# The five RMS norms' 1/sqrt: from GpSimd's power with one Newton step to a bit trick with three Newton steps on VectorE

## The diff under test

GpSimd's `root` (two adds and a power with exponent -0.5 for each norm and token tile) goes, with its events and columns. VectorE's `rstd`, which made one Newton step, now waits for the sums of squares itself, adds them up with EPS, makes a first guess by shifting the bits and subtracting from a magic number, and does three Newton steps. The order of VectorE's program around `rstd` stays.

```diff
             def rstd(l, ti):
                 k = slice(ti, ti + 1)
                 y = NR[l][:, k]
-                h, z = (x[:, k] for x in (rs_h, rs_z))
-                dve.wait_ge(*MEAN.of(l, ti))
-                ts(h, NSE[l][:, k], -16.0, None, ALU.mult).then_inc(*dve.tick())
+                i, h, z, e, v = (x[:, k] for x in (rs_i, rs_h, rs_z, rs_e, rs_v))
+                inv = 1.0 / 1024
+                if l == 0:
+                    dve.wait_ge(*SUMSQ.of(0, ti))
+                    ts(v, NSS[0][:, k], inv, EPS, ALU.mult, ALU.add).then_inc(*dve.tick())
+                else:
+                    dve.wait_ge(*SUMSQ.of(l, ti, 0))
+                    ts(e, NSS[l][:, k], inv, EPS, ALU.mult, ALU.add).then_inc(*dve.tick())
+                    dve.wait_ge(*dve.prev)
+                    dve.wait_ge(*SUMSQ.of(l, ti, 1))
+                    ts(v, NSS[l][:, 2 + ti:3 + ti], inv, e, ALU.mult, ALU.add).then_inc(*dve.tick())
                 dve.wait_ge(*dve.prev)
-                dve.wait_ge(*ROOT.of(l, ti))
-                stt(z, y, h, y, ALU.mult, ALU.mult).then_inc(*dve.tick())
-                dve.wait_ge(*dve.prev)
-                stt(y, z, 48.0, y, ALU.add, ALU.mult).then_inc(*dve.mark(RSTD, l, ti))
+                ts(i.bitcast(I32), v.bitcast(I32), 1, None, ALU.logical_shift_right).then_inc(*dve.tick())
+                first = dve.prev
+                ts(h, v, -0.5, 0.0, ALU.mult, ALU.add).then_inc(*dve.tick())
+                half = dve.prev
+                dve.wait_ge(*first)
+                ts(y.bitcast(I32), i.bitcast(I32), -1.0, MAGIC, ALU.mult, ALU.add).then_inc(*dve.tick())
+                dve.wait_ge(*half)
+                for step in range(3):
+                    dve.wait_ge(*dve.prev)
+                    stt(z, y, h, y, ALU.mult, ALU.mult).then_inc(*dve.tick())
+                    dve.wait_ge(*dve.prev)
+                    stt(y, z, 1.5, y, ALU.add, ALU.mult).then_inc(*(dve.tick() if step < 2 else dve.mark(RSTD, l, ti)))
...
-            def root(l, ti):
-                e, y = NSE[l][:, ti:ti + 1], NR[l][:, ti:ti + 1]
-                pool.wait_ge(*SUMSQ.of(l, ti, 0) if l else SUMSQ.of(0, ti))
-                gts(e, NSS[l][:, ti:ti + 1], 1024 * EPS, 0.0, ALU.add, ALU.add).then_inc(
-                    *(pool.tick() if l else pool.mark(MEAN, 0, ti)))
-                own()
-                if l:
-                    pool.wait_ge(*SUMSQ.of(l, ti, 1))
-                    gts(e, NSS[l][:, 2 + ti:3 + ti], e, 0.0, ALU.add, ALU.add).then_inc(*pool.mark(MEAN, l, ti))
-                    own()
-                gtt(y, e, neg_half, ALU.pow).then_inc(*pool.mark(ROOT, l, ti))
...
-            nc.gpsimd.memset(neg_half, -0.5).then_inc(*pool.tick())
             for ti in range(2):
-                root(0, ti)
                 scaled(0, ti)
```

More of the change, by code:

```diff
@@ L246, in program @@
         NR = [cols(2) for _ in range(5)]
-        NSE = [cols(2) for _ in range(5)]
-        neg_half = cols(1)
         rs_i, rs_h, rs_z, rs_e, rs_v = (cols(16) for _ in range(5))
@@ L429, in program @@
         SUMSQ = events("sumsq", [(0, 0), (0, 1)] + [(l, ti, n) for l in range(1, 5) for ti in L2 for n in L2])
-        MEAN, ROOT = (events(f"norm_{x}", [(l, ti) for l in range(5) for ti in L2]) for x in ("mean", "root"))
         RSTD = events("rstd", [(l, ti) for l in range(5) for ti in L2])
@@ L2427, in pool_program @@
             for ti in range(2):
-                root(1, ti)
                 scaled(1, ti)
@@ L2449, in pool_program @@
                 for ti in range(2):
-                    root(2 + l, ti)
                     scaled(2 + l, ti)
@@ L2467, in pool_program @@
                 gtt(x, x, T12[:, ti, :], ALU.add).then_inc(*pool.mark(RES_P, 3, ti))
-            for ti in range(2):
-                root(4, ti)
             x = X[:, 0, 512:1024]
```

## The program it belongs to

```python
def rms_norm(x, g):
    xf = x.astype(jnp.float32)
    y = xf * lax.rsqrt(jnp.mean(xf * xf, axis=-1, keepdims=True) + EPS)   # EPS = 1e-6
    return (y * g.astype(jnp.float32)).astype(x.dtype)

# first_block:  x = x + mixers(rms_norm(x, even_norm_g) @ even_w_in) @ even_w_out       (layer 0)
#               x = x + gla(rms_norm(x, odd_norm_g) @ odd_w_in) @ odd_w_out             (layer 1)
# second_block: twice: h = rmsnorm(x, norm_w) * (1 + scale) + shift; proj = h @ w_in
#               x = x + gate * (merged(proj) @ w_out)                                   (layers 2 and 3)
#               return rmsnorm(x, final_norm_w)                                         (norm 4)
```

## The kernel as it stood

| what | value |
|---|---|
| time, median of 3 runs | 1077.45 us (1077.22 to 1078.86) |
| profiled execution: its own time, its span | 1078.86 us, 1077.1 us |
| TensorE matmul busy | 1022.2 us (95%) |
| VectorE busy | 688.9 us (64%) |
| ScalarE busy | 565.7 us (53%) |
| GpSimd busy | 349.1 us (32%) |
| chain that ended last, by engine | PE 87%, DVE 6%, ACT 4%, POOL 1%, issue 1% |

### Its profile

The page is one execution under the profiler, slowest core; times in us unless marked ns, Lnnn a source line. Parts: engine busy times, 40 slices in busy tenths (PEclk is TensorE's granted clock), DMA queues, the critical chain, the costliest instruction groups (busy, mean ns, idle before and its releaser), DMA issues.

```text
span 1077.1 us, 15446 instructions
## 1 busy us (share of the span) xinstructions
PE 1022.2 (95%) x6084; PEld 898.7 (83%) x6084; DVE 688.9 (64%) x994; ACT 565.7 (53%) x872; POOL 349.1 (32%) x378
## 2 busy tenths in 40 slices
PE   4899999989999899999999989989999999999994
PEld 4688889878978689998899868867999889988883
DVE  5884956878767564455576696654445555658664
ACT  5969667547444754455443344455543555334452
POOL 5700060433520264552453545321653000410002
PEclk9999999999999999999999999989999999999997
DMA  7443433767735587765566556646776346544541
GB/s 238 143 133 97 140 110 105 272 185 242 247 122 169 190 257 222 238 197 160 175 210 182 164 171 206 224 137 194 240 224 193 118 137 179 176 155 153 180 155 59
DMA packets 94441, 191.13 MB, mean 177 GB/s; under 512 B 6769, under 2 KB 10097, under 8 KB 94369
## 3 DMA queue, kind: packets, MB, share of 16 engines
q1 hardware_dynamic: 86256, 164.71, 49.7%
q0 software_dynamic: 6960, 22.71, 6.6%
q10 hardware_dynamic: 1152, 2.72, 0.7%
HBM read 189.07 MB, written 1.05 MB: 177 GB/s over the span
## 4 chain that ended last, share of the span: by engine, by line
PE 87%; DVE 6%; ACT 4%; POOL 1%; issue 1%; DMA 0%; DVEq 0%; ACTq 0%; POOLq 0%
PE G L596 15%; PE G L598 15%; PE G L597 14%; PE G L605 8%; PE G L608 8%; PE G L607 8%; DVE WL L1526 2%; PE B L559 2%; ACT AR L1049 1%; PE G L634 1%; PE G L636 1%; PE G L635 1%; ACT WH L1049 1%; PE B L908 1%; PE B L720 1%
## 5 line engine op out<-in xcount | busy, mean ns | idle before, releaser
L1526 DVE TENSOR_TENSOR WL<-RAW,WH 128x1024 fp32r<-128x1024 f32 (+2 forms) x306 | 396.0, 1297 | 268.0 <-ACT WH L1049 267.2
L1049 ACT ACTIVATE WH<-RAW 128x1024 fp32r<-128x1024 f32 (+2 forms) x306 | 320.3, 1050 | 289.2 <-PE G L598 148.2
L596 PE MATMUL G<-WH,HTh 128*128 128x512 f32 (+1 forms) x564 | 229.1, 406 | 7.2 <-DVE WL L1526 6.8
L605 PE MATMUL G<-HTh,WH 128*128 128x256 f32 x768 | 220.1, 287 | 0.3 <-DVE HTl L1586 0.3
L598 PE MATMUL G<-WL,HTh 128*128 128x512 f32 (+1 forms) x564 | 219.2, 389 | 0.0
L597 PE MATMUL G<-WH,HTl 128*128 128x512 f32 (+1 forms) x564 | 218.4, 387 | 0.0
L608 PE MATMUL G<-HTh,WL 128*128 128x256 f32 x768 | 217.7, 284 | 0.0
L607 PE MATMUL G<-HTl,WH 128*128 128x256 f32 x768 | 217.7, 283 | 0.0
L605 PEld LDWEIGHTS G<-HTh,WH 128*128 128x128 f32 x768 | 147.1, 191 | 2.2 <-issue 2.0
L607 PEld LDWEIGHTS G<-HTl,WH 128*128 128x128 f32 x768 | 147.1, 192 | 0.9 <-issue 0.7
L608 PEld LDWEIGHTS G<-HTh,WL 128*128 128x128 f32 x768 | 147.0, 191 | 0.0
(11 more groups left out here) (343 smaller groups left out, 1334.7 us busy)
## 6 DMA issues: line engine op xcount, KB each, us to landing
RAW<-in_w_in SPq DMA_DIRECT2D x176, 512.0 KB, 3.8
RAW<-in_even_w_in SPq DMA_DIRECT2D x40, 512.0 KB, 3.6
AR<-in_w_ada POOLq DMA_DIRECT2D x80, 256.0 KB, 4.1
RAW<-in_odd_w_in SPq DMA_DIRECT2D x16, 512.0 KB, 4.6
RAW<-in_w_proj_ret SPq DMA_DIRECT2D x16, 512.0 KB, 3.8
RAW<-in_w_out SPq DMA_DIRECT2D x16, 512.0 KB, 3.9
RAW<-in_even_w_out SPq DMA_DIRECT2D x12, 512.0 KB, 4.0
AR<-in_w_ada SPq DMA_DIRECT2D x16, 256.0 KB, 5.3
```

Source lines behind the costliest of these rows:

```text
L596: nc.tensor.matmul(o, xh, wh, start=begins, stop=False)
L605: nc.tensor.matmul(o, fh, h_[:, kx, :], start=begins and f % 2 == 0, stop=False, skip_group_check=True)
L1049: return nc.scalar.activation(out_, ps, ACT.Copy, **kw)
L1526: vt(wl, raw, wh.bitcast(F32), ALU.subtract).then_inc(*dve.mark(LO, n))
```

## On the chip

The kernel now needs 0.52% more time.

| what | before | after |
|---|---|---|
| time, median | 1077.34 us (1076.28 to 1078.86, 4 runs) | 1083.12 us (1082.04 to 1083.72, 4 runs) |
| ratio, 95% interval | | 1.0052 (1.0040 to 1.0064) |
| span of the recorded execution | 1077.1 us | 1080.6 us |
| PE busy | 1022.2 us | 1023.9 us |
| DVE busy | 688.9 us | 703.8 us |

The change costs 5.8 us. It was forecast as slower, but by 2.9 us, and the measured time lies above the range. The recorded span grew by 3.5 us. TensorE is busy 1.7 us longer with the same 6084 products, and idle for the rest of it.

What follows compares the result with a forecast made beforehand. Near the seams a serial chain, not TensorE, was taken to bound the kernel. Terms 2.5 + 2.5 - 0.2 - 1.0 - 0.9 = +2.9 us gave 1080.3 us, between 1077.0 and 1082.8 us.

Steps and rivals of the forecast that it cites:

- The price of VectorE's chain: At the seams between layers: about ten dependent one-column VectorE instructions take about 2.2 us for each token tile.
- What a seam costs TensorE: Seams near 231 and 355 us: VectorE's loss reaches TensorE, which waits for low halves; some 2.5 us at each.
- The start: First norm: VectorE can start once the sum is ready at 5.97 us; -1.0 us counted of 2 us possible.
- The seam into layer 3: Third seam, 712 us: VectorE can start earlier, as GpSimd first finishes a residual add; gain and loss about cancel, -0.2 us.
- The end: Last norm: 2.1 us in place of 3.0 us from sum to rstd; -0.9 us, inherited by final weight load and scaling.
- The strongest case against slower: Start gains its whole 2 us, VectorE's extra seam work mostly hides behind TensorE: about 1075.5 us; faster by over 0.2%: chance 0.08.

Runs made afterwards that it cites:

- second recording: The whole change run once more, unaltered, against the kernel before: 1083.01 us, ratio 1.0048, where before took 1078.51 us beside it.

## Afterwards

### Why the prediction was right in direction and too small in size

**The main cause.** The change makes the kernel 5.8 us slower because of the seams into layers 1 and 2, the places where one layer's sum is normed for the next. There VectorE's chain for the norm grows from about 1.1 us (first tile of 128 tokens) and 0.6 us (second tile) to 2.2 us for each, and TensorE stands waiting for what VectorE makes next. With the change at these two seams alone the kernel took 1086.03 us against 1077.38 us; with it at the first and the last norm alone, 1074.90 us; with the whole change but one Newton step in place of three at the two seams, 1077.38 us.

**The price of VectorE's chain: right in size.** The forecast put the new chain at 2.2 us by the durations of the old instructions; it took 2.18 us (355.89 to 358.07 us). It said that 2.5 us of the growth would reach TensorE at each of the two seams. Where TensorE's waits were filled with unread products and the granted clock stayed at 1.0, the seams cost 2.47, 2.52 and 2.50 us (by so much later TensorE's products start behind a seam than in the recording of before). The place was another: the forecast read the loss off TensorE's wait for the low halves of the normed rows, 0.92 us before at the second seam. That wait grew only to 1.31 us; the rest came as new waits for the scaled rows, 0.69 and 1.52 us for the two tiles at the first seam, 0.78 and 0.99 us at the second.

**What a seam costs TensorE: the step that failed.** The forecast priced TensorE's longer waits as waiting time only and had no term for its clock. In the change the two seams cost 3.68 and 3.85 us, and 3.67 and 3.65 us in a second recording, some 1.2 us more each. The wait for the scaled rows of tile 1, absent before, became 1.52 and 0.99 us, and behind it the granted clock fell to 1.2 GHz: its mean was 0.55 and 0.58 in the stretches right behind the seams, where before it was 1.00. Over all recordings of these two seams, all six with the long chain and unfilled waits show the fall, one of four with filled waits, and none of six with a shorter chain. The Trainium skill, "TensorE: Matmul & The Clock Gate", section "What's actually happening", says that the gate sets the clock by how busy the engine has recently been; at these two seams the traces agree, by these counts. The same page's section "Terms" takes the time throttled times the share of clock lost as the price: for a stretch of 3.6 us at a mean of 0.55 that is an estimate of 1.6 us, where the seam lost about 1.2 us, and the measurement decides.

The loss depends on where the fall comes. With the change at the two seams alone, the clock fell ahead of TensorE's waits for tile 1 at the second seam, the waits shrank, and the seam cost 2.55 us, no more than the filled ones. How much of the measured time the clock takes is shown by the traces only: with the waits filled at two seams the kernel took 1082.48 us, and at all three 1081.28 us, with intervals that overlap the change's.

**The start: right in kind, too small.** The forecast expected 1.0 us from beginning the first norm before GpSimd's memsets end. The first product of layer 0 came 1.5 to 1.9 us earlier in all five kernels with the new first norm; the first weight piece now sets the limit. In the chain that ended last its load runs until 12.34 us, and its split on ScalarE and VectorE leads to that product at 16.38 us.

**The seam into layer 3: right in size, in part by luck.** It was to change by -0.2 us, since VectorE could begin earlier, not having to wait for GpSimd's residual add; the change moved it by 0.0 us in both recordings. VectorE did begin earlier: TensorE's wait for tile 0's rows went from 1.71 to 1.07 us, and new waits of 0.76 and 1.32 us came at tile 1. But the clock, which the forecast left out, changed as well: its mean from 717 to 724 us was 0.54 before and 0.77 after. With the waits of the other two seams filled and none of this one's, it was 1.00, so long waits alone don't bring the fall; and the seam's cost was then 0.02 us, the same as with the fall. What the old norm costs here with the clock up is not shown.

**The end: right in kind, a little smaller.** 0.9 us were forecast; from the last product to the end the change gained 0.8 and 0.6 us. From the finished sum to the 1/sqrt it took 2.34 us, where 2.1 us were forecast.

**The strongest case against slower: half of it came.** It had the start gain 2 us and VectorE's extra work hide behind TensorE. Up to the end of layer 0 the change gained 2.5 and 1.9 us in its two recordings; but of the 2.7 us by which VectorE's two chains grow at a seam, all but about 0.2 us reached TensorE.

**The sum.** Against the trace of before, the second recording, whose execution took just the median of its runs (1083.01 us), gives -1.9 us up to the end of layer 0, +3.7 and +3.7 us at the seams into layers 1 and 2, -0.7 us within layer 2, and -0.6 us at the end: +4.15 us. The forecast's terms made +2.9 us. The recorded execution of before took 1078.86 us, 1.5 us above the median of its runs (1077.34 us); with these 1.5 us the sum comes to 5.7 us, beside the measured 5.8 us. Where they lie was not traced, since before had one recording. Executions of before spread from 1076.28 to 1079.84 us, and beside the second recording their median was 1078.51 us, which makes the loss there 4.5 us.

Also open are the 0.7 us within layer 2. They go with one wait of TensorE for the weights' low halves, at 637 us of the trace of before: 3.4 us there, 2.7 us in the recordings that gained. The kernel with only its first and last norm changed gained them too; the one with only the seams into layers 1 and 2 changed did not, nor in full the two with filled waits, whose norms are those of the change. So they don't hang on the norm alone.

### What to carry to other kernels

A chain of one-column instructions on an engine that is 64% busy is not free where that engine's program order puts it ahead of what the bottleneck engine waits for next: at the first seam 0.9 us more of chain (three Newton steps against one) made TensorE's wait 0.9 us longer, 1.52 against 0.62 us. A prediction that lengthens a wait of TensorE should look at the granted clock behind that wait and price a fall of it, here half as much again as the waiting; it should also look for a further wait behind the fall, which can hide it, as at the seam that cost 2.55 us. The same trade can be right at one place and wrong at another: on VectorE the norm gained 2.5 us at the start and end, where GpSimd was late or slower, and lost at the seams, where GpSimd had done its part for tile 1 ahead of time.

### What was not expected of the hardware

VectorE's scaling of 128x512 took 2.55 us at the start (8.11 us) and 0.49 us at the other places, and it ended at 10.66 us, just behind GpSimd's memset that ran beside it from 8.55 to 10.37 us. In all six recordings with the new first norm it took 2.55 to 2.76 us; in the two with the old one it came behind the memsets and took 0.49 us. The Trainium skill, "GPSIMD Engine Reference", section "1. Specifications", says that GpSimd's SBUF interfaces are shared with VectorE; this trace agrees, with 2.55 us against 0.49 us, though at the seams VectorE kept its 0.49 us beside GpSimd's own scaling of rows. The longer scaling is not in the chain that ended last, which runs over the first weight piece there.
